# Last feed-forward stage: high and low input parts side by side in one 512-column product, weight casts between the copy and the silu

### Which function is being tuned?

```python
def swiglu(h, w13, w2):
    up, gate = jnp.split(h @ w13, 2, axis=-1)      # w13: 1024 x 5632
    return (jax.nn.silu(gate) * up) @ w2           # w2: 2816 x 1024
...
for l in range(DEPTH):                             # DEPTH = 2
    last = l == DEPTH - 1
    ...
    x = x + 0.5 * m[2] * swiglu(modulate(rmsnorm(x, norm_w[l, 0]), m[0], m[1]), ffn1_w13[l], ffn1_w2[l])
    ...
    x = x + 0.5 * m[8] * swiglu(modulate(rmsnorm(x, norm_w[l, 2]), m[6], m[7]), ffn2_w13[l], ffn2_w2[l])
    if not last:
        xc = ...                                   # the same for the 256 context tokens
return x
```

### Which lines change?

Only k = 3 (the last feed-forward) is altered. `hL` is no longer used there: the low part of the input is written beside the high part, into columns 256 to 511 of `hH`. For every 128 x 128 block of `WH` one matmul of 512 columns replaces two of 256, except in unit 0, where the low matmuls stay apart; the bank's left half then holds high x high plus the `WL` products, its right half the low product. ScalarE copies the right halves of the two banks to `sg` (`low_halves`), VectorE adds the left halves (`sides`), and silu and the gating read `sg`. TensorE frees a bank pair by `side_sum` and not by the gating. The cast of unit u+3 (the odd one of the next group) stands on ScalarE between the copy of the odd unit and its silu; it stood after the `hidH` cast of the group. VectorE's `WL` subtraction of that unit stays after `hidL`. The total of the last modulation vector (`mod_total_gate`, `mod_row_gate`) comes a unit later. Two semaphores are merged or dropped at the start (`mod_t`, `eps_ready`).

```diff
# ScalarE, ffn(k)
                 for i in range(GROUPS):
                     u, g = n + 2 * i, g0 + i
-                    if i:
+                    if i and k < 3:
                         prep(u + 1)
...
+                    def low_halves(e):
+                        act.wait_ge(half_done, 2 * (u + e + 1))
+                        if e == 0:
+                            act.wait_ge(hid_lo, g)
+                        nc.scalar.copy(sg[:, e, :].rearrange("p (a c) -> p a c", a=2), PS[:, 2 * e:2 * e + 2, S:T2]).then_inc(side_low, 1)
+
+                    def silu(e):
+                        if k == 3:
+                            act.wait_ge(side_sum, 2 * i + e + 1)
...
+                        src = sg[:, e, 0:T] if k == 3 else PS[:, e, 0:T]
+                        nc.scalar.activation(sg[:, e, 0:T], src, ACT.Silu).then_inc(silu_done, 1)
+
+                    if k == 3:
+                        low_halves(0)
+                        prep(u + 2, rows=i == GROUPS - 1)
+                        silu(0)
+                        if i in (1, 2):
+                            act.wait_ge(out_t, i)
+                            nc.scalar.copy(x_tok[i - 1], PS[:, 2 + 2 * i:4 + 2 * i, :].rearrange("p a (b c) -> p (a b) c", b=2)).then_inc(xtok_done, 1)
+                        low_halves(1)
+                        if i < GROUPS - 1:
+                            prep(u + 3)
+                        silu(1)
...
# VectorE
-                    nc.vector.scalar_tensor_tensor(hL[:, kt, own], sq[:, kt, own], shift[:, kt, c:c + 1],
+                    dst = hL[:, kt, own] if two else hH[:, kt, S:T2]
+                    nc.vector.scalar_tensor_tensor(dst, sq[:, kt, own], shift[:, kt, c:c + 1],
...
+                def sides(f):
+                    e = f % 2
+                    o = sg[:, e, :].rearrange("p (a c) -> p a c", a=2)
+                    dve.wait_ge(side_low, f + 1)
+                    nc.vector.tensor_tensor(o, o, PS[:, 2 * e:2 * e + 2, 0:S], ALU.add).then_inc(side_sum, 1)
+
+                def up(e):
+                    return sg[:, e, S:T2] if k == 3 else PS[:, 2 + e, 0:T]
...
                     mods(2 * i)
+                    if k == 3:
+                        sides(2 * i)
+                        prep(u + 2, rows=i == GROUPS - 1)
+                        dve.wait_ge(side_sum, 2 * i + 1)
                     dve.wait_ge(silu_done, 2 * g + 1)
-                    nc.vector.tensor_tensor(sg[:, 0, 0:T], sg[:, 0, 0:T], PS[:, 2, 0:T], ALU.mult).then_inc(gated_a, 1)
-                    prep(u + 2, rows=i == GROUPS - 1)
+                    nc.vector.tensor_tensor(sg[:, 0, 0:T], sg[:, 0, 0:T], up(0), ALU.mult).then_inc(gated_a, 1)
+                    if k < 3:
+                        prep(u + 2, rows=i == GROUPS - 1)
                     mods(2 * i + 1)
+                    if k == 3:
+                        sides(2 * i + 1)
+                        dve.wait_ge(side_sum, 2 * i + 2)
                     dve.wait_ge(silu_done, 2 * g + 2)
-                    nc.vector.tensor_tensor(sg[:, 1, 0:T], sg[:, 1, 0:T], PS[:, 3, 0:T], ALU.mult).then_inc(gated_b, 1)
+                    nc.vector.tensor_tensor(sg[:, 1, 0:T], sg[:, 1, 0:T], up(1), ALU.mult).then_inc(gated_b, 1)
...
# TensorE
+            def side_tile(n, m, o, step=nothing):
+
+                wh, wl = weights(n % 2)
+                cols = slice(m * P, (m + 1) * P)
+                pe.wait_ge(hi_ready, 2 * n + m + 1)
+                for kt in range(KT - 1):
+                    mm(o, wh[:, kt, cols], hH[:, kt, :], start=kt == 0, stop=False)
+                    if kt in (2, 5):
+                        step()
+                pe.wait_ge(lo_ready, 2 * n + m + 1)
+                for kt in range(KT):
+                    mm(o[:, 0:S], wl[:, kt, cols], hH[:, kt, 0:S], start=False, stop=False, skip_group_check=True)
+                    if kt == 1:
+                        step()
+                mm(o, wh[:, KT - 1, cols], hH[:, KT - 1, :], start=False, stop=True).then_inc(half_done, 1)
+
+            def side_unit(n, bank, steps):
+
+                for m in range(2):
+                    side_tile(n, m, PS[:, bank - m, :], step=lambda: steps.pop(0)())
+                    if m == 0:
+                        steps.pop(0)()
...
                 for f in range(2, FT):
-                    pe.wait_ge((gated_a, gated_b)[f % 2], g0 + f // 2)
+                    if k == 3:
+                        pe.wait_ge(side_sum, f - 1)
+                    else:
+                        pe.wait_ge((gated_a, gated_b)[f % 2], g0 + f // 2)
                     steps = [nothing] * 7
                     if f - 1 in ends and k < 3:
                         steps[5] = lambda: mod_total(ends[f - 1])
-                    elif f - 1 in ends:
+                    elif k == 3 and f - 2 in ends:
                         steps[1] = mod_total_gate
-                    unit_cols(n + f, 2 + f % 2, hH, hL, T, step=-2, between=steps)
+                    if k == 3:
+                        side_unit(n + f, 1 + 2 * (f % 2), steps)
+                    else:
+                        unit_cols(n + f, 2 + f % 2, hH, hL, T, step=-2, between=steps)
```

More of the change, by code:

```diff
@@ L243, in hybrid_backbone @@
         mod_parts = sem("mod_parts")
+        side_low = sem("side_low")
+        side_sum = sem("side_sum")
         x_t = sem("x_t")
         x_ready = sem("x_ready")
-        eps_ready = sem("eps_ready")
         cst_zero = sem("cst_zero")
         mod_row = sem("mod_row")
-        mod_t = sem("mod_t")
         coefg_ready = sem("coefg_ready")
@@ L458, in mod_sums, with beside @@
             return mraw[:, 1, c * D:(c + 1) * D]
+        def beside(n):
+            return n >= START[("ffn_in", 3)]
         ADDED = 6
@@ L647, in _ @@
             nc.gpsimd.memset(qeps, P * EPS)
-            nc.gpsimd.memset(epsc[:, 1:2], 1.0).then_inc(eps_ready, 1)
+            nc.gpsimd.memset(epsc[:, 1:2], 1.0)
             nc.gpsimd.memset(cst[:], 0.0).then_inc(cst_zero, 1)
@@ L748, in _ @@
                                  ACT.Silu).then_inc(cond_silu, 1)
-            act.wait_ge(eps_ready, 1)
             def square(n, kt, c=None):
@@ L838, in ffn @@
                     u, g = n + 2 * i, g0 + i
-                    if i:
+                    if i and k < 3:
                         prep(u + 1)
[L841 to L844, removed]
-                    prep(u + 2, rows=i == GROUPS - 1)
-                    if k == 3 and i in (1, 2):
-                        act.wait_ge(out_t, i)
-                        nc.scalar.copy(x_tok[i - 1], PS[:, 2 + 2 * i:4 + 2 * i, :].rearrange("p a (b c) -> p (a b) c", b=2)).then_inc(xtok_done, 1)
@@ L849, in ffn @@
-                    act.wait_ge(half_done, 2 * (u + 2))
-                    nc.scalar.activation(sg[:, 1, 0:T], PS[:, 1, 0:T], ACT.Silu).then_inc(silu_done, 1)
+                    def low_halves(e):
[7 more added lines that the diff above has]
+                        else:
+                            act.wait_ge(half_done, 2 * (u + e + 1))
+                            if e == 0 and g:
+                                act.wait_ge(hid_lo, g)
+                        src = sg[:, e, 0:T] if k == 3 else PS[:, e, 0:T]
+                        nc.scalar.activation(sg[:, e, 0:T], src, ACT.Silu).then_inc(silu_done, 1)
@@ L1270, in first_columns @@
                 else:
-                    dve.wait_ge(mod_t, 1)
+                    dve.wait_ge(first_t, 2)
                 own = [t[:, 0:2 * KT].rearrange("p (q e j) -> p e j q", q=2, e=2)[:, part]
@@ L1945, in _, with nothing @@
             mm = nc.tensor.matmul
+            def nothing():
+                pass
             def mm3(o, wh, wl, ah, al, start, stop, rest=False):
@@ L1998, in cols_high @@
                     mm(o, wh[:, kt, cols], hH[:, kt, own], start=kt == 0, stop=False)
-                    mm(o, wl[:, kt, cols], hH[:, kt, own], start=False, stop=False)
+                    mm(o, wl[:, kt, cols], hH[:, kt, own], start=False, stop=beside(n) and kt == KT - 1)
             def cols_low(n, kt, c, end, bank, step=1):
@@ L2004, in cols_low @@
                 for m in range(2):
-                    ins = mm(PS[:, bank + m * step, own], wh[:, kt, m * P:(m + 1) * P], hL[:, kt, own], start=False, stop=kt == KT - 1)
+                    if beside(n):
+                        ins = mm(PS[:, bank + m * step, S:T2], wh[:, kt, m * P:(m + 1) * P], hH[:, kt, S:T2], start=False, stop=kt == KT - 1,
+                                 skip_group_check=True)
+                    else:
+                        ins = mm(PS[:, bank + m * step, own], wh[:, kt, m * P:(m + 1) * P], hL[:, kt, own], start=False, stop=kt == KT - 1)
                     if end:
@@ L2040, in first_two @@
                     for m in range(2):
+                        if beside(n):
+                            side_tile(n + 1, m, PS[:, bank + m * way, :])
+                            continue
                         cols, o = slice(m * P, (m + 1) * P), PS[:, bank + m * way, own]
```

(12 more changed lines are left out.)

### What did one profiled run look like?

The page is one execution under the profiler, slowest core; times in us unless marked ns, Lnnn a source line. Parts: engine busy times, 40 slices in busy tenths (PEclk is TensorE's granted clock), DMA queues, the critical chain, the costliest instruction groups (busy, mean ns, idle before and its releaser), DMA issues.

```text
span 2209.7 us, 29932 instructions
## 1 busy us (share of the span) xinstructions
PE 2193.4 (99%) x12317; PEld 1915.0 (87%) x12317; DVE 1394.2 (63%) x1928; ACT 921.0 (42%) x1392; POOL 209.3 (9%) x314
## 2 busy tenths in 40 slices
PE   8999999999999999999999999999999999999999
PEld 7888888988888888888888898888889899999997
DVE  6998822677666565586762277665227868677754
ACT  4323222667644454332222153222126766555442
POOL 0000000000432340000000000000000034330000
PEclk9999999999999999999999999999999999999999
DMA  9776522221312222355543236565332243346864
GB/s 327 212 236 187 184 96 96 78 77 41 95 58 80 84 67 81 110 172 171 175 149 111 98 109 197 177 186 171 105 97 86 66 128 115 115 134 188 243 186 157
DMA packets 300385, 300.86 MB, mean 136 GB/s; under 512 B 9648, under 2 KB 267288, under 8 KB 300248
## 3 DMA queue, kind: packets, MB, share of 16 engines
q1 hardware_dynamic: 299648, 298.69, 43.6%
q10 hardware_dynamic: 600, 0.25, 0.0%
HBM read 297.86 MB, written 1.05 MB: 135 GB/s over the span
## 4 chain that ended last, share of the span: by engine, by line
PE 92%; DVE 4%; ACT 2%; DMA 1%; issue 1%; POOL 0%; SPq 0%; ACTq 0%; DVEq 0%
PE PS L1963 14%; PE PS L1964 14%; PE PS L1969 14%; PE PS L1949 6%; PE PS L1950 6%; PE PS L1951 6%; PE PS L1983 5%; PE PS L1988 5%; PE PS L1984 5%; PE PS L2530 2%; PE PS L2607 1%; PE PS L2107 1%; PE PS L2103 1%; PE PS L2102 1%; PE PS L2063 1%; PE PS L2541 1%
## 5 line engine op out<-in xcount | busy, mean ns | idle before, releaser
L1225 DVE TENSOR_TENSOR WL<-raw,WH 128x1024 fp32r<-128x1024 f32 x392 | 474.4, 1247 | 334.3 <-ACT WH L742 334.0
L742 ACT CAST WH<-raw 128x1024 fp32r<-128x1024 f32 x392 | 392.2, 1047 | 371.1 <-PE PS L1951 259.5
L1963 PE MATMUL PS<-hH,WH 128*128 128x512 f32 (+1 forms) x1536 | 540.7, 362 | 0.4 <-DVE sg L1495 0.4
L1964 PE MATMUL PS<-hL,WH 128*128 128x512 f32 (+1 forms) x1536 | 538.1, 360 | 0.0
L1969 PE MATMUL PS<-hH,WL 128*128 128x512 f32 (+1 forms) x1536 | 335.0, 360 | 0.0
L1963 PEld LDWEIGHTS PS<-hH,WH 128*128 128x128 f32 x1536 | 290.0, 189 | 44.2 <-DVE sg L1495 0.8
L1964 PEld LDWEIGHTS PS<-hL,WH 128*128 128x128 f32 x1536 | 290.2, 189 | 43.3 <-issue 0.2
L1969 PEld LDWEIGHTS PS<-hH,WL 128*128 128x128 f32 x1536 | 263.9, 189 | 43.6
L1253 DVE SCALAR_TENSOR_TENSOR mraw<-mraw,cst 128x1024 f32<-128x1024 f32 x196 | 242.3, 1278 | 17.4 <-DMA mraw<-in_w_mod 15.0
L1949 PE MATMUL PS<-hidH,WH 128*128 128x512 f32 (+1 forms) x576 | 214.5, 372 | 0.0
L1951 PE MATMUL PS<-hidH,WL 128*128 128x512 f32 (+1 forms) x576 | 213.9, 371 | 0.0
(11 more groups left out here) (295 smaller groups left out, 3563.8 us busy)
## 6 DMA issues: line engine op xcount, KB each, us to landing
raw<-in_ffn_w SPq DMA_DIRECT2D x176, 512.0 KB, 5.2
mraw<-in_w_mod SPq DMA_DIRECT2D x132, 512.0 KB, 4.6
raw<-in_w_in SPq DMA_DIRECT2D x52, 1024.0 KB, 5.2
raw<-in_ffn_w SPq DMA_DIRECT2D x44, 1024.0 KB, 4.8
raw<-in_w_branch_attn SPq DMA_DIRECT2D x8, 1024.0 KB, 5.1
raw<-in_w_branch_gla SPq DMA_DIRECT2D x8, 1024.0 KB, 5.1
raw<-in_w_out SPq DMA_DIRECT2D x8, 1024.0 KB, 5.1
mfirst_b<-in_w_mod SPq DMA_DIRECT2D x8, 512.0 KB, 12.0
```

The source lines that it names most:

```text
L742: nc.scalar.copy(half(WH, n % 2, e, rows), half(raw, n % 2, e, rows)).then_inc(hi_ready, 1)
L1225: nc.vector.tensor_tensor(half(WL, n % 2, e, rows), half(raw, n % 2, e, rows), half(WH, n % 2, e, rows).bitcast(F32), ALU.subtract).then_i ...
L1963: mm(o, wh[:, kt, cols], rh[:, kt, 0:T], start=kt == 0, stop=False)
L1964: mm(o, wh[:, kt, cols], rl[:, kt, 0:T], start=False, stop=False)
```

### How fast was the old version?

| | before |
|---|---|
| median of 3 runs | 2211.21 us (2211.21 to 2211.22) |
| profiled execution: time / span | 2211.45 / 2209.7 us |
| granted TensorE clock, mean | 1.0 of full |
| PE / PEld busy | 2193.4 us (99%) / 1915.0 us (87%) |
| DVE / ACT busy | 1394.2 us (63%) / 921.0 us (42%) |
| chain that ended last: PE / DVE / ACT / DMA | 92% / 4% / 2% / 1% |
| weight loads of 512 KB (`raw<-in_ffn_w`): median from issue to landing | 5.2 us |

### Did it help?

The edit hardly moved the run time (+0.33%).

| | before | changed |
|---|---|---|
| median time, same chip | 2211.31 us (2211.21 to 2212.04) | 2218.93 us (2218.0 to 2220.74) |
| ratio | | 1.0033, 95% interval 1.0023 to 1.0043 |
| profiled execution: time / span | 2211.45 / 2209.7 us | 2218.00 / 2216.2 us |
| PE / DVE / ACT busy | 2193.4 / 1394.2 / 921.0 us | 2191.5 / 1406.4 / 934.3 us |
| chain that ended last: PE / DVE / ACT / DMA | 92 / 4 / 2 / 1% | 88 / 5 / 3 / 2% |

The change made the kernel 0.33% slower; the spans of the two traces differ by 6.5 us.

What follows compares the result with a forecast made beforehand. The prediction took TensorE to bound this stage, never waiting, with the rest hidden behind it. From 2211.2 us it took 4.5 us off and added 5 to 10 us of stalls: about 2213.3 us, range 2206.8 to 2218.5.

Steps and rivals of the forecast that it cites:

- The gain: Last feed-forward, units 1 to 21: 336 merged pairs at 0.227 in place of 0.240 us cut TensorE's work by 4.5 us.
- The loop: Odd units' load, cast, silu, gating, hidH, hidL, WL: 12.8 to 14.1 us with modulation steps against TensorE's 11.1 us.
- the size of the stalls: TensorE stalls 1.7 to 3.0 us at units 7, 9 and 11 each, 5 to 9 us; 0 to 1.3 us more without modulation steps.
- the landing of the second half: In the modulation stretch, the second half of an odd unit's weights lands 5.2 (page's median) to 6.5 us after issue.
- The strongest counter-case: Loads land sooner as a stalled TensorE thins traffic, or slack is larger; the whole 4.5 us stays, ending at 2206.7 us.
- VectorE's load and the bank release: Last feed-forward: an add of about 0.65 us per unit and release by side_sum fit within 5.55 us, costing TensorE nothing.

### Why was the prediction wrong?

The main cause of the slowdown: in the last feed-forward stage the cast of the next odd unit of weights was put ahead of the odd unit's silu, while the `WL` subtraction of that unit stayed behind the group's gating, `hidH` and `hidL`, and its own load waits for the `WL` of the odd unit before. That closed a loop of 14.03 us for every two units, against 11.17 us of TensorE's work, and waiting for `WL` cost TensorE 9.3 us, while the merged matmuls saved 3.65 us. With that cast alone put back the kernel took 2210.14 us, with the cast order alone and no merging 2224.92 us, both beside 2211.70 us for the kernel before; the changed kernel took 2218.93 us beside 2211.31 us.

- **The gain.** Forecast: 336 merged pairs at 0.0133 us, 4.5 us. Measured: 3.65 us, since a merged matmul of 512 columns takes 0.230 us here (1.61 / 7), not the 0.226 us that 512-column products show in earlier stages. The mechanism holds, the term was 0.8 us too large. The Trainium skill, "TensorE: Matmul & The Clock Gate", section "Back-to-back issue gap", gives N/2.4 + 2.5 ns for the gap of a single matmul of N columns at the higher clock; by that, an estimate, a pair would save 2.5 ns. The trace disagrees: (2.88 - 2.793) / 8 is 10.9 ns a pair, and it decides.
- **The loop.** Forecast: the load-cast-silu-gate-hidH-hidL-WL loop, 12.8 to 14.1 us in the stretch with modulation steps, 11.2 to 11.8 us without. This was right. It measured 14.03 us with them; the one turn ahead of them, unit 3's cast to unit 5's, took 11.70 us; behind them TensorE did not wait.
- **The step that failed** is the size of the stalls: "units 7, 9 and 11 then stall TensorE by 1.7 to 3.0 us each, 5 to 9 us", with 0 to 1.3 us more, summed to 2213.3 us. That sum has room for 6.6 us of stalls; the middle of its own 5 to 10 us gives 2214.2 us. Measured were 9.3 us: 2.9 us at each of the three units, near the top of that range, and 0.7 us at units 3 and 5. The term behind it is the landing of the second half, put at 5.2 to 6.5 us: it took 6.4 us in each of the three turns. The lower end came from the median over all loads of the kernel, and of its 86 second halves 69 had no modulation load just ahead. The 17 that had one landed after 6.2 to 7.5 us in the kernel before, so the lower end did not belong to this stretch. With 6.4 us the same sum gives 2.1 + 6.4 + 1.0 + 2.2 + 2.3 = 14.0 us a turn, 8.5 us over three turns beyond TensorE's 11.17 us each; with the 0.7 us and less 3.65 us that is 2216.9 us.
- **The strongest counter-case** was that a stalled TensorE thins the traffic and loads land sooner. It did thin (98% to 82% DMA share), and the landing stayed 6.4 us, with the modulation load and both halves, 1.5 MB, issued within 0.9 us each time. So the counter-case failed.
- **VectorE's load and the bank release** were forecast to cost TensorE nothing. Right: with the modulation loads moved behind the next weight loads, and the same work on VectorE, the kernel took 2208.46 us.
- **A term that the sum did not have** is TensorE's clock. The traced execution took 2218.00 us, all the others of the changed kernel 2218.74 to 2220.74 us, at a mean granted clock of 0.998 or 0.999 where the traced one and 25 executions of the kernel before show 1.0. That is 0.7 to 2.7 us more, and it is what carried the median from inside the forecast range (up to 2218.5) to just outside it. A fall behind the waits of 3 us is the likely cause; it is not shown for this kernel. The last section has the trace of another kernel in which one fall of some 3 us, worth some 1.8 us, gives a mean of 0.999. Part of the spread may be chance: the kernel before varies by 2.4 us over 25 executions at a clock of 1.0.
- **A part that nothing explains.** The traced execution had lost 0.7 us before the stage began, which the change is not shown to cause. With the 9.3 us and less 3.65 us it makes up the 6.5 us between the spans, to 0.1 us; whether the other executions had it is not known.

### What carries over to other kernels?

When an operation moves between engines' queues, follow one buffer round: from its load, through every in-order neighbour that now stands between, to the release that starts the next load, and compare the turn with the work of the bottleneck engine for the same number of units, not the engines' busy times. A loop with a load in it is to be summed with the landing time seen in that very stretch, with the same loads beside it. The merging itself saves 3.65 us of TensorE's work, of which the traces keep 2.0 to 2.4 us once the loop is cut: by moving the cast back (2210.14 us), by taking `WL` ahead of the gating (2209.92 us), or by not issuing another load ahead of the one that is waited for (2208.46 us), all beside 2211.70 us. Only the last has an interval clear of 1 (0.9976 to 0.9995). That it is the best of the three is not shown: inside the stage it loses 1.5 us to waits, the others 1.2 and 1.7 us, so the lower time must lie elsewhere.

### What did the runs show of the hardware?

TensorE's clock fell behind a wait of 3.2 us. In the kernel before with the cast order alone, TensorE stood still from about 2090.5 to 2093.67 us, after shorter waits in the same stretch (1.58 us until 2088.82 us), and the next matmuls ran at half speed. Windows of that trace (start:end, length, busy PE, PEld, DVE, ACT, POOL, granted clock, DMA share, GB/s) and the first matmuls behind the wait:

```profile
2089.00:2092.00 3.00, 1.51 (x12) 1.31 (x12) 2.54 (x3) 2.18 (x4) 0.00 (x0) 1.00 0.19 45
2092.00:2094.00 2.00, 0.33 (x1) 0.34 (x2) 2.00 (x4) 0.50 (x1) 0.00 (x0) 0.96 0.15 30
2094.00:2096.00 2.00, 2.00 (x3) 0.71 (x3) 2.00 (x2) 0.00 (x0) 0.00 (x0) 0.50 1.10 320
2096.00:2098.00 2.00, 2.00 (x9) 1.23 (x8) 0.86 (x2) 0.00 (x0) 0.00 (x0) 0.69 0.92 232
2098.00:2100.00 2.00, 2.00 (x19) 2.00 (x18) 0.58 (x1) 0.00 (x0) 0.00 (x0) 1.00 1.09 318
```

```profile
2093.67 3.65 PE L2150 MATMUL PS<-mraw,ones_r 128*128 128x512 f32 x4 [3.15 <-DVE mraw L1255]
```

The same four matmuls in the timeline of the kernel before:

```profile
2082.08 1.88 PE L2148 MATMUL PS<-mraw,ones_r 128*128 128x512 f32 x4
```

The granted clock is 0.50, the lower level (1.2 GHz), from 2094 to 2096 us and back at 1.0 by 2098 us; four matmuls took 3.65 us there, and 1.88 us in the kernel before at full clock, so the fall gave some 1.8 us on top of the wait. The Trainium skill, "TensorE: Matmul & The Clock Gate", section "What's actually happening", says that idleness throttles the clock and activity releases it; this trace agrees. In the trace of the changed kernel waits of 2.6 us left the clock at 1.0.

The second thing is that neither view of waits gives the time that a wait cost. At unit 7 of the changed kernel the matmuls stood idle for 2.61 us and the weight loads for 3.04 us:

```profile
2057.98 1.77 PE L2081 MATMUL PS<-hH,WH 128*128 128x512 f32 x7
2062.36 1.01 PEld L2086 LDWEIGHTS PS<-hH,WL 128*128 128x128 f32 x8 [3.04 <-DVE WL L1250]
2063.66 0.62 PE L2081 MATMUL PS<-hH,WH 128*128 128x512 f32 x2
```

This tile took 5.68 us from its start to that of the next (2057.98 to 2063.66), in place of 2.79 us: 2.89 us were lost. Over the stage the matmuls' view shows 8.1 us, the weight loads' 10.1 us, and the starts of the tiles 9.3 us. The starts decide.
